# An encoder block's expert down projection: expert values as the stationary operand, output by model dimension in two passes

## The chip, the cores and the metric

The kernel runs on one core of a Trainium2 chip, in one launch. TensorE (PE) multiplies: a stationary operand of 128x128 is loaded, a moving operand of up to 512 columns streams through it, and the sums are kept in PSUM, eight banks of 512 fp32 per partition. VectorE (DVE), ScalarE (ACT) and GpSimd (POOL) do the elementwise work, SyncE (SP) issues the DMAs. The engines run on their own and meet at semaphores. The metric is the device time of one execution in microseconds (us).

## The reference, cut to what matters

The block takes x, 256 tokens of 2048 values in float32. A token mixer (two attention branches with gates) adds to x and gives x1. Then comes the expert channel mixer: each token picks, in 8 heads, 16 of 16,384 experts by product keys, and adds the chosen experts' values weighted by a gate and by the GELU of the dot product with the expert's `u`. Last is an RMS norm over the 2048 values of a token.

```python
def block_fn(args):
    tb, ib, gb = args
    u = expert_u[ib]
    a = jax.nn.gelu(jnp.einsum('thkd,td->thk', u, tb), approximate=False)
    vv = expert_v[ib]
    return jnp.einsum('thk,thkd->td', (gb * a).astype(vv.dtype), vv)
...
x = x + peer_ffn(h, peer_wq, peer_keys, peer_u, peer_v)
return rms_norm(x, norm_final_g)
```

The kernel computes the expert mixer densely: all 16,384 dot products for every token (stage `u`), times a gate that is zero for the experts that a token did not choose, then the product with all expert values (stage `down`).

## The kernel before, in words

The work is a chain of stages of matrix products: qk, v, gate, o, out, pq, u, down. Every stage streams its weights from HBM in chunks of 128 partitions by 1024 fp32 (512 KB), in the order of one ring that goes through all stages: SP loads chunk c into `raw` (four slots, once the lo of chunk c-4 is done), ACT casts it to `hi` (four slots, `hi_of`, L523), DVE subtracts to get the remainder `lo` (two slots, `lo_of`, L808: it waits for hi and for the use of chunk c-2), and PE multiplies and counts `chunk_used`. Operands are fp32r, a reduced form of fp32, and full precision is made of three products: hi x hi, hi x lo and lo x hi. The engines' loops step over bodies of four chunks; a body's four steps s = 0 to 3 are unrolled, and `Fori` loops over the bodies.

Stages qk, v, gate, out and u have the weight as the stationary operand and the activations as the moving one (`products`, L1313 and L1320). The moving operand holds 256 tokens' hi and lo side by side, 512 columns. For each of a chunk's eight 128-wide pieces there is one matmul of hi with all 512 columns ("highs") and one of lo with the 256 hi columns ("lows"). Even chunks do their highs first, odd ones their lows. The upper half of a bank is copied by ACT into `upper` and DVE adds the two halves (`sum_of`, L814; `normed_sum_of`, L819). Stage pq (`added`, L1343) takes three matmuls of 256 columns per piece.

Stage down is built the other way. Chunk (j, half) holds, for the 128 experts of group j, 1024 of the 2048 output values. The activations `act[:, j, :]` are the stationary operand: ACT casts them to `act_hi` (L773), DVE subtracts `act_lo` (L1270), once per two chunks. The weights hi and lo stream, 512 columns at a time (`down`, L1574): per chunk, two token tiles tt x three products x two column halves, 12 matmuls of 512 columns. The output, 256 tokens by 2048 values, fills all eight banks over the whole stage. The banks are opened by eight matmuls with zeros (L1566) while PE waits for the first `act_lo`. The last two chunks are done token tile by token tile; PE waits for both lo's first.

After that DVE adds x1 from HBM bank by bank (L1290), ACT squares a token tile with its sum along the free axis (L794), DVE and ACT make the reciprocal root of one number per token (L1295, `rsqrt_of`), and DVE multiplies by it and by the gain, which has been spread over the partitions by a 1 MB DMA in the middle of down (L1300). SP stores in four DMAs (L451).

For that x1 must be in token-major layout. It is made in the other one (model dimension in the partitions), so in stage pq PE turns it with 32 transposes, four behind each second chunk from the third body on (`squares_and_turns`, L1510), ACT copies them (`turned`, L709), and SP stores the result to HBM behind all pq loads (L431). The load back (L439) goes out when u is over and its `move` operand is free. In pq DVE also ranks the key scores (`rank`, L1107 to L1121) and splits the next operand (`split_h2`, L1095), after a norm (`norm2`, L1084 to L836) and GpSimd's multiply by it (`xr`, L483).

Of the kernel before, what the change touches and what calls it, by code (L numbers as in the profile page):

```python
# [94 lines left out]
TURN_BANKS = (2, 3, 4)  # L95
TURNS = len(TURN_BANKS)
TURN0 = 2 * BODY
# [90 lines left out]
def build(nc, A, out):  # L188
    with ExitStack() as ctx:
# [24 lines left out]
        def small(name, shape, dt=F32):  # L214
# [22 lines left out]
        one_j = [small(f"one_j{i}", [P, 2, P]) for i in range(2)]  # L237

        zero = nc.alloc_sbuf_tensor_at("zero", [P, 512], BF16, offset=ident_at)

        act_hi = [at(f"act_hi{i}", one_at + i * KB, [P, T], F32R) for i in range(2)]
        act_lo = [at(f"act_lo{i}", one_at + (2 + i) * KB, [P, T], F32R) for i in range(2)]
# [29 lines left out]
        x1_nat = at("x1_nat", ARENA + 32 * KB, [P, TT, D])  # L272
# [26 lines left out]
        x2 = at("x2", MOVE + 14 * KB, [P, TT, D])  # L299

        g_final = at("g_final", ARENA, [P, D])
        squares = at("squares", ARENA + 8 * KB, [P, D])
        y = at("y", ARENA + 16 * KB, [P, TT, D])
# [4 lines left out]
        x1_dram = nc.dram_tensor("x1_scratch", [P, TT * D], F32)  # L308
# [19 lines left out]
        raw_hi, raw_ready = sem("raw_hi"), sem("raw_ready")  # L328
        rstd_done, rstd_turned, rstd_kept = sem("rstd_done"), sem("rstd_turned"), sem("rstd_kept")
# [11 lines left out]
        x1_turned, x1_copied, x1_out = sem("x1_turned"), sem("x1_copied"), sem("x1_out")  # L341
# [10 lines left out]
        zero_ready, down_done = sem("zero_ready"), sem("down_done")  # L352
        x2_in, g_final_in, x2_ready, x2_sq, y_ready, y_out = (
            sem("x2_in"), sem("g_final_in"), sem("x2_ready"), sem("x2_sq"), sem("y_ready"), sem("y_out"))
# [11 lines left out]
        def _(sp):  # L366
# [24 lines left out]
            sp.dma_start(sinks[:], spread(A["sink_a"], A_Q)).then_inc(const_in, 16)  # L391

# [46 lines left out]
            sp.dma_start(x2[:].rearrange("p a d -> p (a d)"), x1_dram.ap()).then_inc(x2_in, 16)  # L439
            with sp.Fori(1, CHUNKS["down"] // BODY // 2) as it:  # L440
                for s in range(BODY):
                    load("down", it, s)
            sp.wait_ge(act_lo_ready, 40)
            sp.dma_start(g_final[:], spread(A["g_final"], D)).then_inc(g_final_in, 16)
            with sp.Fori(CHUNKS["down"] // BODY // 2, CHUNKS["down"] // BODY) as it:
                for s in range(BODY):
                    load("down", it, s)
            for n in range(2 * TT):
                sp.wait_ge(y_ready, n + 1)
                tt, half = n // 2, slice(n % 2 * D // 2, (n % 2 + 1) * D // 2)  # L450
                sp.dma_start(out[tt * P:(tt + 1) * P, half], y[:, tt, half]).then_inc(y_out, 16)  # L451
            sp.wait_ge(y_out, 16 * 2 * TT)
# [3 lines left out]
        def _(pool):  # L456
# [48 lines left out]
            pool.wait_ge(act_ones, TT * PH + 3)  # L505
            nc.gpsimd.memset(zero[:], 0.0).then_inc(zero_ready, 1)

            pool.wait_ge(experts_ready, 1)
            with pool.Fori(0, PAIRS // BODY) as it:
                for s in range(BODY):  # L510
                    pool.wait_ge(one_j_ready, it * BODY + (s + 1))
                    g = gate_t[:, bass.ds(it * 2 * BODY + 2 * s, 2)].unsqueeze(2).to_broadcast([P, 2, P])
                    nc.gpsimd.tensor_tensor(one_j[s % 2][:], one_j[s % 2][:], g, ALU.mult).then_inc(one_j_gated, 1)  # L513


        @block.scalar
        def _(a):
# [165 lines left out]
            a.wait_ge(const_in, 16 * 3)  # L683
# [14 lines left out]
            def keep_h2(it, s):  # L698
                k = it * BODY + s - TURN0
# [3 lines left out]

            def turned(it, s):
                k = it * BODY + s - TURN0
                if s % 2 and 0 <= k < KT:
                    n = k // 2
                    a.wait_ge(x1_turned, n + 1)
                    nc.scalar.copy(x1_nat[:, n // 4, (n % 4) * 512:(n % 4) * 512 + 512], ps[TURN_BANKS[n % TURNS]][:]  # L709
                                   ).then_inc(x1_copied, 1)  # L710

# [16 lines left out]
            left = run(a, body, "pq", (root2, 0), (keep_h2, 0), (turned, 3), (keep_scores, 3), (keep_top, 4),  # L728
# [42 lines left out]
            def act_hi_of(j, r):  # L771
                a.wait_ge(chunk_used, j * 2 + CHUNK0["down"] - 2 + RAW)
                nc.scalar.copy(act_hi[r][:], pick1(act, j)).then_inc(act_hi_ready, 1)  # L773

            a.wait_ge(gated, PAIRS + 2)
            act_hi_of(0, 0)

            def down(it, last=False):
                c0 = CHUNK0["down"]
                for s in range(BODY):  # L780
                    if not (last and s >= 2):
                        hi_of(c0, it, s + 2)
                    if s % 2 == 0 and not (last and s == 2):
                        act_hi_of(it * 2 + s // 2 + 1, (s // 2 + 1) % 2)
            with a.Fori(0, CHUNKS["down"] // BODY - 1) as it:
                down(it)
# [880 lines left out]
```

## Time and profile before

| | |
|---|---|
| time, median of 3 runs | 2279.6 us (2277.62 to 2280.28) |
| the profiled execution | 2278.16 us, of which the span of its instructions is 2276.2 us |
| granted TensorE clock, mean | 0.997 |
| PE, PE weight loads | busy 2240.5 us (98%), 1957.0 us (86%) |
| DVE, ACT, POOL | busy 1521.4 us (67%), 1053.1 us (46%), 157.8 us (7%) |
| DMA | 415.73 MB, 183 GB/s over the span |

Busy time is the union of an engine's instructions; matmuls are pipelined, so a matmul's own duration is longer than the distance to the next one, and the pace is read from the starts. The granted clock is TensorE's share of 2.4 GHz. An idle time in brackets is the time an engine waited before an instruction, with the releaser that came last. In the chain of waits each piece is work that the piece behind it waited for. L12 is line 12 of the kernel.

### The profile page before, as it was taken

The numbers are of one execution on the slowest core, as the hardware profiler recorded it, in microseconds if no ns is written. First come the engines' busy times: TensorE is split into PE (matmuls) and PEld (weight loads), VectorE is DVE, ScalarE is ACT, GpSimd is POOL, SyncE is SP. The second block draws the span as 40 slices with busy tenths as digits, with TensorE's granted clock in tenths as the row PEclk, the third lists the DMA queues.
The fourth block names the chain that finished last, engine by engine and source line by source line (L and its number), as shares of the span: only waits on it lengthen the run. The fifth ranks groups of instructions, "written<-read, shape, count | busy, mean of one in ns | idle before, by whom it ended". The sixth has DMA issues, their size and how long they took to land.

```text
span 2276.2 us, 40524 instructions
## 1 busy us (share of the span) xinstructions
PE 2240.5 (98%) x12484; PEld 1957.0 (86%) x12484; DVE 1521.4 (67%) x2471; ACT 1053.1 (46%) x1539; POOL 157.8 (7%) x194
## 2 busy tenths in 40 slices
PE   7999999999999999999999999999999999999997
PEld 6888888889899988888888888888888888888885
DVE  5555566667768888879999998555555555555555
ACT  5444454446455544454444444444444444444443
POOL 0000000000002221121111111000000000000000
PEclk9999999999999999999999999999999999999998
DMA  6655544445564655554454444556555556666664
GB/s 219 232 188 190 177 164 157 150 146 213 183 205 149 204 177 183 180 180 163 160 166 159 164 162 161 192 185 221 193 193 191 193 191 210 194 193 193 193 193 139
DMA packets 114701, 415.73 MB, mean 183 GB/s; under 512 B 12974, under 2 KB 15662, under 8 KB 114022
## 3 DMA queue, kind: packets, MB, share of 16 engines
q1 hardware_dynamic: 114662, 415.23, 54.8%
q8 instruction: 22, 0.36, 0.1%
q14 instruction: 17, 0.14, 0.0%
HBM read 410.94 MB, written 4.24 MB: 182 GB/s over the span
## 4 chain that ended last, share of the span: by engine, by line
PE 97%; DVE 2%; DMA 0%; issue 0%; ACT 0%; DVEq 0%; SPq 0%; ACTq 0%
PE ps L1313 36%; PE ps L1574 30%; PE ps L1320 19%; PE ps L1343 7%; PE ps L1551 3%; PE ps L1418 1%; PE ps L1436 1%; DVE lo L808 1%; PE ps L1427 0%; DMA x_t<-x_t 0%; PE ps L1521 0%; DVE y L1300 0%; PE ps L1510 0%; DMA raw<-w_qk 0%; PE ps L1409 0%
## 5 line engine op out<-in xcount | busy, mean ns | idle before, releaser
L808 DVE TENSOR_TENSOR lo<-raw,hi 128x1024 fp32r<-128x1024 f32 x760 | 933.1, 1228 | 646.9 <-PE ps L1574 335.1
L1313 PE MATMUL ps<-move,hi 128*128 128x512 f32 x3584 | 886.8, 395 | 10.7 <-ACT hi L523 9.9
L523 ACT CAST hi<-raw 128x1024 fp32r<-128x1024 f32 x760 | 791.5, 1047 | 211.8 <-DMA raw<-w_down 110.9
L1313 PEld LDWEIGHTS ps<-move,hi 128*128 128x128 f32 x3584 | 653.8, 189 | 133.4 <-issue 9.9
L1320 PE MATMUL ps<-move,lo 128*128 128x256 f32 x3584 | 490.7, 286 | 5.9 <-DVE lo L808 5.0
L1320 PEld LDWEIGHTS ps<-move,lo 128*128 128x128 f32 x3584 | 467.6, 192 | 30.2 <-DVE lo L808 8.3
L531 ACT COPY upper<-ps 128x256 f32<-128x256 f32 x224 | 83.5, 373 | 582.9 <-PE ps L1313 582.9
L1574 PE MATMUL ps<-hi,act_hi 128*128 128x512 f32 x1024 | 315.5, 389 | 1.6 <-DVE lo L808 1.5
L1574 PE MATMUL ps<-lo,act_hi 128*128 128x512 f32 x1024 | 315.3, 389 | 0.0
L1574 PE MATMUL ps<-hi,act_lo 128*128 128x512 f32 x1024 | 315.2, 389 | 0.0
L1574 PEld LDWEIGHTS ps<-hi,act_hi 128*128 128x128 f32 x1024 | 192.0, 188 | 42.3 <-DVE lo L808 1.9
L1574 PEld LDWEIGHTS ps<-lo,act_hi 128*128 128x128 f32 x1024 | 192.2, 188 | 40.0
L1574 PEld LDWEIGHTS ps<-hi,act_lo 128*128 128x128 f32 x1024 | 192.2, 188 | 39.9
L773 ACT CAST act_hi<-act 128x256 fp32r (+1 forms) x128 | 52.2, 408 | 195.0 <-PE ps L1574 195.0
L513 POOL TENSOR_TENSOR one_j<-one_j,gate_t 128x256 f32<-128x256 f32 x128 | 78.5, 614 | 337.9 <-DVE one_j L1216 337.9
L1343 PE MATMUL ps<-move,hi 128*128 128x256 f32 x512 | 96.2, 286 | 3.5 <-DVE lo L808 3.5
L1223 DVE TENSOR_TENSOR act<-act,ps 128x256 f32 (+1 forms) x128 | 95.4, 745 | 0.0
L1343 PEld LDWEIGHTS ps<-move,hi 128*128 128x128 f32 x512 | 80.9, 192 | 4.0 <-DVE lo L808 4.0
L1551 PE MATMUL ps<-one_j,one_i 128*128 128x128 f32 x512 | 77.8, 274 | 0.1
L1551 PEld LDWEIGHTS ps<-one_j,one_i 128*128 128x128 f32 x512 | 72.5, 191 | 5.4 <-issue 0.5
L1343 PE MATMUL ps<-move,lo 128*128 128x256 f32 x256 | 72.4, 283 | 0.0
L1343 PE MATMUL ps<-att,hi 128*128 128x256 f32 x384 | 69.8, 284 | 0.0
(171 smaller groups left out, 1193.5 us busy)
## 6 DMA issues: line engine op xcount, KB each, us to landing
raw<-w_u SPq DMA_DIRECT2D x256, 512.0 KB, 3.3
raw<-w_down SPq DMA_DIRECT2D x256, 512.0 KB, 4.1
raw<-w_qk SPq DMA_DIRECT2D x68, 512.0 KB, 3.3
raw<-w_gate SPq DMA_DIRECT2D x64, 512.0 KB, 3.3
raw<-w_out SPq DMA_DIRECT2D x32, 512.0 KB, 3.3
raw<-w_pq SPq DMA_DIRECT2D x32, 512.0 KB, 3.4
raw<-w_v SPq DMA_DIRECT2D x28, 512.0 KB, 3.3
raw<-w_o SPq DMA_DIRECT2D x24, 512.0 KB, 3.3
```

The lines of the kernel that those rows point to most:

```text
L513: nc.gpsimd.tensor_tensor(one_j[s % 2][:], one_j[s % 2][:], g, ALU.mult).then_inc(one_j_gated, 1)
L523: nc.scalar.copy(hi[slot][:], raw[slot][:]).then_inc(hi_ready, 1)
L531: nc.scalar.copy(upper[e][:], ps[e][:, T:2 * T]).then_inc(upper_ready, 1)
L773: nc.scalar.copy(act_hi[r][:], pick1(act, j)).then_inc(act_hi_ready, 1)
L808: nc.vector.tensor_tensor(lo[s % LOS][:], raw[s % RAW][:], hi[s % RAW][:].bitcast(F32), ALU.subtract).then_inc(lo_ready, 1)
L1223: nc.vector.tensor_tensor(a2, a2, ps[2 + s % 2][:, 0:2 * P].rearrange("p (u j) -> p u j", u=2), ALU.mult).then_inc(gated, 1)
L1313: ins = nc.tensor.matmul(ps[bank][:], hi[slot][:, col:col + P], m, start=begins, stop=ends)
L1320: ins = nc.tensor.matmul(ps[bank][:, 0:T], lo[lslot][:, col:col + P], m[:, 0:T], start=False, stop=False, skip_group_check=True)
L1343: ins = nc.tensor.matmul(ps[bank][:, 0:T], w[:, col:col + P], x, start=begins, stop=ends)
L1418: ins = nc.tensor.matmul(ps[banks + g][:, u * T:(u + 1) * T], q_now[:, g, u * P:(u + 1) * P], k(g), start=True, stop=True)
L1551: ins = nc.tensor.matmul(ps[2 + s % 2][:, u * P:(u + 1) * P], one_i[:, u, :], one_j[s % 2][:, u, :], start=True, stop=True)
L1574: ins = nc.tensor.matmul(ps[4 * tt + 2 * (s % 2) + c][:], a[:, tt * P:(tt + 1) * P], w[:, c * 512:(c + 1) * 512], start=False, stop=stop, ...
```

## The change: what it does

In stage down the weights become the stationary operand, and the activations the moving one, as in stage u. The output is by model dimension: bank d holds 128 output values by 512 columns, and 16 tiles are needed, so the stage runs in two passes of 128 chunks over all experts, one for each half of the model dimension; the host orders `w_down` for that. A chunk now has 8 highs of 512 and 8 lows of 256 columns, each into its own bank. The activations of an expert group are cast and split in both passes, once per chunk (`act_now`, four slots). The last two chunks of a pass run bank by bank (`last_body`); then ACT copies the bank's upper half, DVE adds the halves and x1 (`keep_tiles`). The second pass starts behind that, bank by bank. x1 stays in its layout, so the transposes, their copies and the zero matmuls go, and the store of x1 moves ahead, between the loads of pq's second and third body. The final norm works in that layout: squares on ACT, summed over the partitions by PE with a matrix of ones, the first pass's eight tiles folded by GpSimd, the reciprocal root over 256 columns in all partitions, the gain as an ACT scale in place, and the last multiply in three DVE parts and one on GpSimd. The gain is now 8 KB, loaded at the start.

The core of the diff:

```diff
@@ loads
-            with sp.Fori(1, CHUNKS["pq"] // BODY) as it:
+            for s in range(BODY):
+                load("pq", 1, s)
+            sp.wait_ge(x1_ready, KT)
+            sp.dma_start(x1_dram.ap(), flat(x1[:])).then_inc(x1_out, 16)
+            with sp.Fori(2, CHUNKS["pq"] // BODY) as it:
                 for s in range(BODY):
                     load("pq", it, s)
-            sp.wait_ge(x1_copied, 8)
-            sp.dma_start(x1_dram.ap(), x1_nat[:].rearrange("p a d -> p (a d)")).then_inc(x1_out, 16)
...
@@ GpSimd
+            pool.wait_ge(x2_sq, 1)
+            for n in (4, 2, 1):
+                nc.gpsimd.tensor_tensor(sq2[:, 0:n, :], sq2[:, 0:n, :], sq2[:, n:2 * n, :], ALU.add).then_inc(sq_folded, 1)
+                pool.wait_ge(sq_folded, {4: 1, 2: 2, 1: 3}[n])
+            pool.wait_ge(rstd2_ready, 1)
+            pool.wait_ge(x2_scaled, 1)
+            nc.gpsimd.tensor_tensor(x2[:, 0:4, :], x2[:, 0:4, :], rstd2[:].unsqueeze(1).to_broadcast([P, 4, T]), ALU.mult
+                                    ).then_inc(y_pool, 1)
...
@@ ScalarE
+            def keep_tiles(half):
+                for d in range(KT // 2):
+                    n = half * KT // 2 + d
+                    a.wait_ge(tile_done, n + 1)
+                    if n >= 2:
+                        a.wait_ge(x2_ready, n - 1)
+                    nc.scalar.copy(upper[d % 2][:], ps[d][:, T:2 * T]).then_inc(tile_upper, 1)
+                    if half and d:
+                        square_tile(d - 1)
...
+            down(HALF - 1, 0, last=True)
+            for s in range(2):
+                hi_of(CHUNK0["down"], HALF, s)
+                act_hi_of(HALF, s, s)
+            keep_tiles(0)
+            down(HALF, 1)
+            a.wait_ge(x2_ready, KT // 2)
+            nc.scalar.activation(sq2[:], x2[:, 0:KT // 2, :], ACT.Square).then_inc(x2_sq, 1)
...
@@ VectorE
+            def down(it, half, last=False):
                 for s in range(BODY):
                     if not (last and s == 3):
                         lo_of(CHUNK0["down"], it, s + 1)
-                    if s % 2 == 0 and not (last and s == 2):
-                        act_lo_of(it * 2 + (s // 2 + 1), (s // 2 + 1) % 2)
+                        act_lo_of(it, s + 1, (it - HALF * half) * BODY + s + 1)
+            def add_x1(n):
+                v.wait_ge(tile_added, n + 1)
+                nc.vector.tensor_tensor(x2[:, n, :], x2[:, n, :], upper[n % 2][:], ALU.add).then_inc(x2_ready, 1)
+            def keep_tiles(half):
+                for d in range(KT // 2):
+                    n = half * KT // 2 + d
+                    v.wait_ge(tile_upper, n + 1)
+                    nc.vector.tensor_tensor(upper[d % 2][:], ps[d][:, 0:T], upper[d % 2][:], ALU.add).then_inc(tile_added, 1)
+                    add_x1(n)
...
+            keep_tiles(0)
+            lo_of(CHUNK0["down"], HALF, 0)
+            act_lo_of(HALF, 0, 0)
...
+            keep_tiles(1)
+            v.wait_ge(sq_summed, 8)
+            did(nc.vector.tensor_scalar(mean2[:], ps[0][:, 0:T], 1.0 / D, EPS, ALU.mult, ALU.add))
+            wait()
+            rsqrt_of(mean2[:], work2[:], rstd2[:], 3)
+            v.sem_inc(rstd2_ready, 1)
+            for q in range(1, 4):
+                v.wait_ge(x2_scaled, max(1, 4 * q - 4 + 1))
+                part = x2[:, 4 * q:4 * q + 4, :]
+                nc.vector.tensor_tensor(part, part, rstd2[:].unsqueeze(1).to_broadcast([P, 4, T]), ALU.mult).then_inc(y_dve, 1)
...
@@ TensorE
-                k = it * BODY + s - TURN0
-                if s % 2 and 0 <= k < KT:
...
-                        ins = nc.tensor.transpose(ps[TURN_BANKS[n % TURNS]][:, k * P:(k + 1) * P],
-                                                  x1[:, n % 4 * 4 + k, n // 4 * P:(n // 4 + 1) * P], ident[:])
...
+            def down_chunk(it, s, first=None):
+                if s % 2:
+                    chunk_there(it, s)
+                    for d in range(8):
+                        lows(s, d)
+                    for d in range(8):
+                        ins = highs(s, d)
+                else:
+                    pe.wait_ge(hi_ready, it * BODY + (CHUNK0["down"] + s + 1))
+                    pe.wait_ge(act_lo_ready, it * BODY + (s + 1))
+                    for d in range(8):
+                        if first:
+                            pe.wait_ge(tile_added, d + 1)
+                        highs(s, d, begins=first is not None)
+                    chunk_there(it, s)
+                    for d in range(8):
+                        ins = lows(s, d)
+                ins.then_inc(chunk_used, 1)
+            def last_body(it, half):
+                down_chunk(it, 0)
+                down_chunk(it, 1)
+                chunk_there(it, 2)
+                chunk_there(it, 3)
+                for d in range(8):
+                    highs(2, d)
+                    ins2 = lows(2, d)
+                    lows(3, d)
+                    ins = highs(3, d, ends=True)
+                    ins.then_inc(tile_done, 1)
+                    if half and d >= 3:
+                        sum_squares(d - 3)
+                pe.wait_ge(tile_done, 8 * half + 8)
+                pe.sem_inc(chunk_used, 2)
+            def sum_squares(d):
+                if d == 0:
+                    pe.wait_ge(sq_folded, 3)
+                    pe.wait_ge(tile_added, KT // 2 + 1)
+                    nc.tensor.matmul(ps[0][:, 0:T], ones[:], sq2[:, 0, :], start=True, stop=False)
+                pe.wait_ge(x2_sq, d + 2)
+                ins = nc.tensor.matmul(ps[0][:, 0:T], ones[:], sq3[d % 4][:], start=False, stop=d == 7)
+                ins.then_inc(sq_summed, 1)
...
@@ host
-        "w_down": np.ascontiguousarray(f["peer_v"][0].reshape(NK, NK, 2, CW).transpose(1, 2, 0, 3).reshape(-1, P, CW)),
+        "w_down": np.ascontiguousarray(f["peer_v"][0].reshape(NK, NK, 2, CW).transpose(2, 1, 0, 3).reshape(-1, P, CW)),
```

## Rows read from the trace of the kernel before

**Rows 1.** The page, part 1: span, then busy time by engine.
```profile
span 2276.2 us, 40524 instructions
...
PE 2240.5 (98%) x12484; PEld 1957.0 (86%) x12484; DVE 1521.4 (67%) x2471; ACT 1053.1 (46%) x1539; POOL 157.8 (7%) x194
```

**Rows 2.** The page, part 4: the chain that ended last, shares by line.
```profile
PE ps L1313 36%; PE ps L1574 30%; PE ps L1320 19%; PE ps L1343 7%; PE ps L1551 3%; PE ps L1418 1%; PE ps L1436 1%; DVE lo L808 1%; PE ps L1427 0%; DMA x_t<-x_t 0%; PE ps L1521 0%; DVE y L1300 0%; PE ps L1510 0%; DMA raw<-w_qk 0%; PE ps L1409 0%
```

**Rows 3.** Busy time in stretches: length, PE, PEld, DVE, ACT, POOL, clock, DMA share, GB/s.
```profile
1415.00:1555.00 140.00, 140.00 (x806) 123.73 (x805) 79.22 (x103) 68.19 (x100) 0.00 (x0) 1.00 0.56 187
1565.00:2255.00 690.00, 690.00 (x3045) 571.31 (x3044) 353.10 (x381) 305.07 (x379) 0.00 (x0) 1.00 0.60 195
800.00:977.00 177.00, 177.00 (x982) 152.27 (x981) 147.77 (x326) 83.28 (x122) 36.61 (x30) 1.00 0.55 181
```

**Rows 4.** The chain in time, stages u and down: start us, us, what.
```profile
1415.32 3.65 PE ps L1313 x16
...
1554.48 3.65 PE ps L1313 x16
1564.18 691.23 PE ps L1574 x3048
2256.88 3.02 PE ps L1574 x12
```

**Rows 5.** The page, part 5: groups of instructions, count, busy us, mean ns.
```profile
L531 ACT COPY upper<-ps 128x256 f32<-128x256 f32 x224 | 83.5, 373 | 582.9 <-PE ps L1313 582.9
...
L1270 DVE TENSOR_TENSOR act_lo<-act,act_hi 128x256 fp32r<-128x256 f32 x128 | 53.7, 420 | 2.3 <-ACT act_hi L773 2.3
```

**Rows 6.** Timeline at the end of down: start us, us, instruction, idle before.
```profile
2254.79 0.61 PE L1574 MATMUL ps<-hi,act_lo 128*128 128x512 f32 x2
2255.51 1.23 DVE L808 TENSOR_TENSOR lo<-raw,hi 128x1024 fp32r<-128x1024 f32 x1 [1.50 <-PE ps L1574]
```

**Rows 7.** Stretches around two idle times of PE, columns as in rows 3.
```profile
41.90:45.80 3.90, 0.00 (x0) 0.00 (x0) 3.65 (x7) 1.96 (x3) 0.00 (x0) 1.00 0.57 222
45.90:49.30 3.40, 3.40 (x12) 3.11 (x13) 1.80 (x3) 0.00 (x0) 0.00 (x0) 0.50 0.55 182
...
696.60:699.30 2.70, 0.00 (x1) 0.00 (x0) 2.70 (x3) 2.45 (x5) 2.70 (x2) 1.00 0.00 0
```

**Rows 8.** The chain in time, first norm and what follows.
```profile
39.77 1.76 DVE work L825
...
43.25 0.44 DVE rstd_in L836
...
45.86 2.07 PE ps L1320 x8
47.93 4.41 PE ps L1313 x16
```

**Rows 9.** Timeline in pq, DVE and GpSimd side by side.
```profile
696.73 5.88 DVE L808 TENSOR_TENSOR lo<-raw,hi 128x1024 fp32r<-128x1024 f32 x2
...
693.47 11.40 POOL L483 TENSOR_TENSOR xr<-x,rstd 128x1024 f32<-128x1024 f32 x4 [15.97 <-DVEq L1089]
```

**Rows 10.** Timeline of the tail: the last DVE instructions.
```profile
2270.61 2.48 DVE L1300 SCALAR_TENSOR_TENSOR y<-x,stat,g_final 128x1024 f32<-128x1024 f32 x2
```

**Rows 11.** The chain in time, stage pq.
```profile
686.66 0.43 PE ps L1498 x2
...
750.74 5.75 PE ps L1343 x48
757.37 5.76 PE ps L1343 x48
763.57 5.75 PE ps L1343 x48
```

**Rows 12.** Timeline of DVE in a pair of chunks of pq with transposes.
```profile
753.72 1.23 DVE L808 TENSOR_TENSOR lo<-raw,hi 128x1024 fp32r<-128x1024 f32 x1 [0.40 <-PE ps L1343]
```

**Rows 13.** DMA issues: queue, count, KB each, median us to landing.
```profile
x_scratch<-x_nat SPq DMA_DIRECT2D x1, 2048.0 KB, 9.5
```

More of the change, by code:

```diff
@@ L237, in build @@
         one_j = [small(f"one_j{i}", [P, 2, P]) for i in range(2)]
-        zero = nc.alloc_sbuf_tensor_at("zero", [P, 512], BF16, offset=ident_at)
-        act_hi = [at(f"act_hi{i}", one_at + i * KB, [P, T], F32R) for i in range(2)]
-        act_lo = [at(f"act_lo{i}", one_at + (2 + i) * KB, [P, T], F32R) for i in range(2)]
+        g_final = small("g_final", [P, KT])
+        act_now = [at(f"act_now{i}", (one_at, MOVE + 16 * KB)[i // 2] + i % 2 * 2 * KB, [P, 2 * T], F32R) for i in range(ACTS)]
         qk = at("qk", ARENA, [P, N_QK, T])
@@ L438, in _ @@
             sp.wait_ge(move_free, 1)
-            sp.dma_start(x2[:].rearrange("p a d -> p (a d)"), x1_dram.ap()).then_inc(x2_in, 16)
-            with sp.Fori(1, CHUNKS["down"] // BODY // 2) as it:
+            sp.dma_start(flat(x2[:]), x1_dram.ap()).then_inc(x2_in, 16)
+            with sp.Fori(1, CHUNKS["down"] // BODY) as it:
                 for s in range(BODY):
                     load("down", it, s)
[L443 to L452, printed above, removed]
+            for n, (ready, count) in enumerate(((y_pool, 1), (y_dve, 1), (y_dve, 2), (y_dve, 3))):
+                sp.wait_ge(ready, count)
+                part = slice(4 * n, 4 * n + 4)
+                sp.dma_start(out[:, part, :], x2[:, part, :]).then_inc(y_out, 16)
+            sp.wait_ge(y_out, 16 * 4)
         @block.gpsimd
@@ L727, in keep_top @@
                                    .rearrange("p t a k -> p t (a k)"), idx_now[e][:]).then_inc(top_kept, 1)
[L728 removed]
+            left = run(a, body, "pq", (root2, 0), (keep_h2, 0), (keep_scores, 3), (keep_top, 4),
                        carried=left, carry=True, peel=CHUNKS["pq"] // BODY)
@@ L787, in _ @@
[L787 to L796 removed]
+                        hi_of(CHUNK0["down"], it, s + 2)
@@ new lines, in _ @@
+            ins.then_inc(x2_scaled, 1)
+            with a.Fori(HALF + 1, 2 * HALF - 1) as it:
+                down(it, 1)
+            down(2 * HALF - 1, 1, last=True)
+            nc.scalar.preload_act_table(ACT.Sqrt)
+            keep_tiles(1)
+            square_tile(KT // 2 - 1)
+            for n in range(KT // 2, KT):
+                scale_tile(n)
+                if n == KT - 2:
+                    a.wait_ge(inv_ready, 3)
+                    nc.scalar.activation(rstd2[:], work2[:], ACT.Sqrt).then_inc(root_ready, 1)
@@ L1591, in _, with highs @@
-            with pe.Fori(0, last) as it:
-                down_body(it, range(BODY))
-            down_body(last, range(2))
-            down_there(last, 2)
-            down_there(last, 3)
-            for tt in range(TT):
-                down(2, tt, last=True)
-                down(3, tt, last=True).then_inc(down_done, 1)
+            def highs(s, d, begins=False, ends=False):
+                return nc.tensor.matmul(ps[d][:], hi[s % RAW][:, d * P:(d + 1) * P], act_now[s % ACTS][:], start=begins, stop=ends)
@@ L1602, in spread @@
+            for half in range(2):
+                it0 = half * HALF
+                down_chunk(it0, 0, first=half)
+                for s in range(1, BODY):
+                    down_chunk(it0, s)
+                with pe.Fori(it0 + 1, it0 + HALF - 1) as it:
+                    for s in range(BODY):
+                        down_chunk(it, s)
+                last_body(it0 + HALF - 1, half)
+            for d in range(5, 8):
+                sum_squares(d)
 def spread(ap, n):
```

171 lines of the change are left out of this document (65 added, 106 removed).

## The prediction

> **What bounds the kernel now.** I read the page's busy shares first: TensorE is busy for 98% of a span of 2276.2 us [rows 1]. Then the chain that ended last: its four largest lines are all matmuls, and the down stage's, L1574, holds 30% [rows 2]. So a stage is priced by the pace of its matmuls plus the gaps between them. Last the stage windows: in the old down stage PE is busy in all 690 of 690 us while VectorE (DVE) is busy in 353, about half [rows 3]. The edits that matter are those that change the pace of the matmuls, or open a place where PE waits for another engine.
>
> **The pace of the products.** A chunk of down streams 6,144 columns either way: 12 matmuls of 512 before, 8 of 512 and 8 of 256 after. The old pace: 3048 matmuls, 254 chunks, in 691.23 us [rows 4], 0.2268 us each and 2.721 us a chunk. The new order of work stands in the old trace under another name: `products` in the u stage issues the same 8 highs and 8 lows per chunk in the same alternation (highs and lows of an even chunk, lows and highs of the odd one), with the same shapes. There 25 pairs of chunks lie between the highs at 1415.32 and those at 1554.48 [rows 4]: 139.16 / 50 = 2.783 us a chunk. The difference of 0.062 us is four more matmuls at some 13 to 15 ns beyond their columns (512 columns at 2.4 GHz are 0.2133 us, the old pace 0.2268). 256 chunks x 0.062 = **+15.8 us**. The floor: if the highs ran at the old 0.2268 instead of the u stage's 3.65/16 = 0.228 [rows 4], 256 x 8 x 0.0014 = 2.9 us less; the ceiling is the row itself.
>
> The Trainium skill puts less on an extra matmul: "TensorE: Matmul & The Clock Gate", section "Back-to-back issue gap", gives columns over the clock plus 2.5 ns for an isolated one. By that the four extra ones cost an estimated 0.010 us a chunk and 2.6 us in all, in place of 15.8. The old down stage's own 0.2268 us is 13 ns above the columns, so I go by the rows; no run yet shows the new kernel's pace.
>
> The other engines keep up with that pace: ACT casts one `act_now` more per two chunks, DVE subtracts one more (0.42 us [rows 5]). DVE has lo (1.23) and act_lo (0.42) per 2.78 us, 59%; the plain u stage at 57% [rows 3] ran without gaps. Nothing for that.
>
> **The head of a last body.** The last two chunks of a pass run bank by bank, so PE waits for lo of the last chunk, whose buffer came free only with the chunk before. Before: the last old matmul started at 2255.02 (the second of the pair at 2254.79), the next at 2256.88 rather than 2255.25, a gap of 1.63 us under lo [rows 6]. After, that happens in both passes, and act_lo is queued behind lo on DVE: 1.63 + 0.34 each (0.42, overlapping 0.08). 2 x 1.97 - 1.63 = **+2.3 us** (2 to 3).
>
> **Between the passes.** New: PE waits for the first act_lo of pass two, which DVE issues only after all eight `keep_tiles` steps and one lo. Queued behind it on PE are all products of pass two. With t=0 at the first matmul of the last body, a tile is four matmuls, 5.57/8 = 0.696 us. ACT sees the first tile some 0.35 after its issue and copies it in 0.37 [rows 5], so DVE begins near 1.45. Per tile DVE does two 0.42-us adds, the second dependent on the first: 0.80 to 0.91, more than the 0.696 of a tile. I take 0.85: the last add ends near 8.3. Then lo 1.23 and act_lo 0.34: PE restarts near 9.9, where its products ended at 5.57. **+4.3 us** (2.5 if DVE kept PE's pace, 6 with more latency). That idle is like the one at 41.9 to 45.8, after which the granted clock stood at 0.50, 1.2 GHz, to 49.3; an idle of 2.7 us near 697 left it at 1.00 [rows 7]. The price at the low level: 8 lows in 2.07 where (5.57 - 3.65)/2 = 0.96 is usual, and 16 highs in 4.41 where 3.65 is [rows 4, 8]: **+1.9 us** (0 to 1.9). At the start of down the zero matmuls go, and some 2.5 us without PE work stay, nearer the 2.7: nothing.
>
> **GpSimd beside DVE.** In pass two GpSimd folds `sq2` (1024, 512 and 256 elements). Its `xr` multiply of 1024 elements and DVE's lo slowed each other: two lo's took 5.88 us with their wait, four multiplies 11.40 [rows 9]. Two or three lo's will be 1 to 2 us late against a slack of 2.78 - 1.77 = 1.0 us: **+1.0 us** (0 to 3.5). The Square and eight scalings on ACT are some 5.5 us between two hi casts, which run up to three chunks (8.3 us) ahead: nothing.
>
> **The tail.** Before: from the last two chunks' start at 2256.88 to the end of the span, 19.3 us; the last DVE instruction ends at 2273.09 and the span ends 3.1 us later [rows 1, 4, 10]. After, with t=0 at the same place: four tiles to 2.8; then behind each tile a sum of squares, an fp32 matmul in two instructions, 0.43 us [rows 11], the first of them double. That puts the last tile at 7.8, its copy, two adds and Square (0.37, three at some 0.42, and latencies) at 9.9, the sum with DVE at 10.7. Then the mean, 0.42, and over 256 elements, where the old tail had one, reciprocal, root and four dependent steps: 3.9 in the first norm, from 39.77 to 43.69 [rows 8], with hand-overs near 15.2. Three DVE multiplies of 1024 elements (1.23) and GpSimd's (2.4 to 3.4), slowing each other as in [rows 9]: 5.9 us, 21.1; output 3.1: 24.2. 24.2 - 19.3 = **+4.9 us** (2.5 without the mutual slowing, 8 with more latency at each of some twelve hand-overs).
>
> **What pq gives back.** Eight groups of four transposes go. A pair of chunks takes 757.37 - 750.74 = 6.63 us with them and 6.20 without [rows 11]. DVE there waits only 0.40 for PE in such a pair [rows 12], so 6.23 is the new pace: 8 x 0.40 = **-3.3 us** (0 to -3.5). ACT's eight copies hide already. SP issues the x1 store earlier, past 24 pq loads that now queue behind it; it took 9.5 us to land [rows 13]. It would go out near 682, and its loads are wanted from 697 on, where PE waits for DVE anyway [rows 9]: nothing, and up to 2 us if that cover were gone. The small g_final load falls in SP's idle time at the start; the 1 MB one in down goes, and PE did not wait for it.
>
> **The sum.** 15.8 + 2.3 + 4.3 + 1.9 + 1.0 + 4.9 - 3.3 = **+26.9 us**. The profiled execution took 2278.16 us (span 2276.2 and 2.0 around it), so 2305.1; the median before is 1.4 above that execution, so **2306.5 us** beside 2279.6.
>
> **Rivals.** *Cheap joints*: DVE keeps PE's pace between the passes, the clock stays up, GpSimd costs nothing and the tail is short: 12.9 + 2 + 2.5 + 2.5 - 3.5 = +16.4, 2296. For it: every term is a chain of estimated latencies. Against: two 0.42-us adds do not fit into 0.696. *Dear joints*: the upper ends, 15.8 + 3 + 6 + 1.9 + 3.5 + 8 = +38, 2318; for it the number of new hand-overs. *Columns alone*: 6,144 columns cost the same in either shape, so the pace term is nothing: 26.9 - 15.8 = +11.1, 2291. Against it stand 25 pairs of equal length in the u stage. (With the Trainium skill's 2.5 ns, as above, it would be an estimated 2293.) *DVE-bound chunks*: lo of odd chunks comes late all along, as where u's first part took 177 us for 982 matmuls, 5.77 a pair of 32, at a DVE share of 148/177, 83% [rows 3]; 0.10 us a chunk, +26 more, 2333. Against: 59% here. *The other side, banks*: the 13 ns belong to matmuls that return to a PSUM bank just written, not to the number of matmuls; the new loop visits eight banks in turn. Then a chunk would take its columns, 2.56 us: 256 x (2.56 - 2.721) = -41 in place of +15.8, -30 in all, 2249. It decides from a chunk under 2.678, where 256 x 0.043 pays the other +11.1. Against: the old down loop already alternates two banks and pays the same 13 ns as the u stage, which stays in one.
>
> **How the numbers follow.** Forecast, 2300 to 2313: 0.60. Cheap joints 0.17, dear joints 0.09, columns alone 0.05, DVE-bound 0.04, banks 0.05. The range 2293 to 2318 takes in the first three, less a few hundredths at their edges. A measurement of this kernel can tell about 0.2% from no change, 4.6 us. Faster needs the banks: 0.05. Within 0.2% nothing lands but a mixture of columns alone and cheap joints: 0.02. Slower: 0.93.
>
> **What would show it.** In the changed profile: the chain's product pairs at 5.57 us in down (5.44 would be columns alone, 5.12 banks); a PE gap of some 4 us in the middle of down, ended by act_lo, with a half-clock stretch behind it; gaps near 2 us at the head of both last bodies; lo's above 2 us beside GpSimd's `sq2`; some 24 us from the last two chunks' start to the end; pairs of 6.23 all through pq. The forecast is wrong if the pace of a pair is off by 0.05 (6 us), or the span grows by less than 17.

## The result and the profile after

The changed kernel takes **2311.4 us**, the median of 4 runs (2310.82 to 2312.43), beside 2279.86 (4 runs, 2277.62 to 2280.28) for the kernel before: a ratio of 1.0140 [1.0128, 1.0153], 31.5 us more. 2306.5 was forecast, with a range of 2293 to 2318. The profiled execution took 2310.96 us with a span of 2308.7, 32.5 more than before's span. The shares that answer to [rows 1, 2], the page's parts 1 and 4, look almost as before, so they don't show where the time went:

```profile
span 2308.7 us, 43301 instructions
...
PE 2262.4 (98%) x13486; PEld 2013.7 (87%) x13486; DVE 1578.3 (68%) x2616; ACT 1102.8 (48%) x1695; POOL 166.9 (7%) x197
...
PE ps L1354 35%; PE ps L1593 20%; PE ps L1361 19%; PE ps L1596 11%; PE ps L1384 7%; PE ps L1582 2%; PE ps L1477 1%; PE ps L1459 1%; DVE lo L839 1%; PE ps L1468 0%; PE ps L1552 0%; DMA x_t<-x_t 0%; DVE act_now L1302 0%; DVE move L892 0%; DMA raw<-w_qk 0%
```

TensorE (PE) is busy for 22 us more, and its idle time grew from 35.7 to 46.3 us. The chain in time (start us, us, what) shows both. First pq, then the joint of u and down, a plain stretch of down, the joint of the passes, and the last body. Before's answer is [rows 4, 11], and this piece of its pq:

```profile
710.91 5.76 PE ps L1343 x48
```

After:

```profile
698.46 4.42 PE ps L1384 x24
...
709.74 5.98 PE ps L1384 x48
...
741.10 5.74 PE ps L1384 x48
...
747.28 5.83 PE ps L1384 x48
...
753.56 5.75 PE ps L1384 x48
...
778.36 1.85 PE ps L1354 x8
...
1560.46 2.82 PE ps L1593 x8
1563.28 2.70 PE ps L1596 x16
...
1571.55 3.65 PE ps L1593 x16
1575.20 1.91 PE ps L1596 x16
...
1905.55 3.65 PE ps L1593 x16
...
1924.24 3.75 PE ps L1593 x8
1927.99 2.94 PE ps L1596 x16
1930.92 3.65 PE ps L1593 x16
...
2281.36 0.47 PE ps L1593
```

L1593 is the highs (512 columns) and L1596 the lows (256). From the highs at 1571.55 to those at 1905.55 there are 60 pairs of chunks in 334.00 us, 5.567 each; the same 16 and 16 matmuls take longer only behind a joint. The stretches of time say why (columns as in [rows 3]; the value behind the five busy times is the granted clock):

```profile
698.50:701.90 3.40, 3.40 (x18) 3.40 (x19) 3.40 (x3) 0.00 (x0) 3.40 (x2) 0.57 0.48 154
1557.90:1560.40 2.50, 0.17 (x1) 0.00 (x0) 1.27 (x4) 1.67 (x5) 0.00 (x0) 1.00 0.55 118
1560.50:1563.90 3.40, 3.40 (x12) 2.83 (x13) 1.28 (x2) 2.13 (x4) 0.00 (x0) 0.65 0.98 419
1565.00:1910.00 345.00, 345.00 (x1985) 304.90 (x1985) 193.57 (x248) 168.59 (x248) 0.00 (x0) 1.00 0.58 190
1920.50:1924.20 3.70, 0.09 (x1) 0.00 (x0) 3.60 (x9) 3.12 (x6) 0.00 (x0) 0.89 0.00 0
1924.30:1931.00 6.70, 6.70 (x26) 5.88 (x27) 2.57 (x4) 1.21 (x2) 0.00 (x0) 0.56 0.47 159
2279.50:2281.30 1.80, 0.04 (x1) 0.00 (x0) 1.56 (x2) 0.00 (x0) 0.00 (x0) 1.00 0.00 0
2281.40:2284.80 3.40, 3.40 (x12) 2.97 (x13) 1.27 (x3) 1.07 (x3) 0.00 (x0) 0.55 0.00 0
```

Four times TensorE stands for 1.8 to 3.7 us (in pq from 695.7 to 698.4) and then starts at its 1.2 GHz level, a granted clock of 0.55 to 0.65 over the stretches shown. Before, [rows 7] had one such place, at 45.9, and the changed kernel has that one too.

**Where the 32.5 us are.** The first product of down starts 3.7 us earlier, at 1560.46, not 1564.18 (0.9 of it stood already at the end of pq's first wait, at 698.46, not 699.33). From there to the last two chunks' start it is 2281.36 - 1560.46 = 720.9 us, where before it was 692.7: +28.2. From there to the end it is 27.3 us against 19.3: +8.0. And 28.2 + 8.0 - 3.7 = 32.5.

### The profile page after: what moved, and what is told of

Its sections match the earlier page's. It is cut to its first block, busy times and chain, and to the rows that moved or that the text cites. A ratio compares the mean times of both kernels' runs of the same rounds, so it can differ in the third digit from the quotient of the medians.

```text
span 2308.7 us, 43301 instructions
## 1 busy us (share of the span) xinstructions
PE 2262.4 (98%) x13486; PEld 2013.7 (87%) x13486; DVE 1578.3 (68%) x2616; ACT 1102.8 (48%) x1695; POOL 166.9 (7%) x197
## 4 chain that ended last, share of the span: by engine, by line
PE 96%; DVE 2%; issue 0%; DMA 0%; ACT 0%; DVEq 0%; SPq 0%; ACTq 0%
PE ps L1354 35%; PE ps L1593 20%; PE ps L1361 19%; PE ps L1596 11%; PE ps L1384 7%; PE ps L1582 2%; PE ps L1477 1%; PE ps L1459 1%; DVE lo L839 1%; PE ps L1468 0%; PE ps L1552 0%; DMA x_t<-x_t 0%; DVE act_now L1302 0%; DVE move L892 0%; DMA raw<-w_qk 0%
## 5 line engine op out<-in xcount | busy, mean ns | idle before, releaser
L1593 PE MATMUL ps<-act_now,hi 128*128 128x512 f32 x2048 | 497.2, 393 | 10.7 <-DVE act_now L1302 10.7
L1593 PEld LDWEIGHTS ps<-act_now,hi 128*128 128x128 f32 x2048 | 377.7, 189 | 84.7 <-DVE lo L839 4.4
L1596 PEld LDWEIGHTS ps<-act_now,lo 128*128 128x128 f32 x2048 | 267.4, 193 | 11.8 <-DVE act_now L1302 0.3
L1596 PE MATMUL ps<-act_now,lo 128*128 128x256 f32 x2048 | 270.6, 284 | 0.1
L1302 DVE TENSOR_TENSOR act_now<-act,act_now 128x256 fp32r<-128x256 f32 x256 | 109.9, 429 | 0.0
L772 ACT CAST act_now<-act 128x256 fp32r (+1 forms) x256 | 102.3, 400 | 0.0
L733 ACT ACTIVATE upper<-upper 128x256 f32<-128x256 f32 x91 | 38.3, 421 | 49.9 <-DVE upper L845 48.2
```

The costliest lines, as they stand in the source:

```text
L772: nc.scalar.copy(act_now[s % ACTS][:, 0:T], pick1(act, j)).then_inc(act_hi_ready, 1)
L1302: nc.vector.tensor_tensor(act_now[s % ACTS][:, T:2 * T], pick1(act, j), act_now[s % ACTS][:, 0:T].bitcast(F32), ALU.subtract).then_inc(act ...
L1593: return nc.tensor.matmul(ps[d][:], hi[s % RAW][:, d * P:(d + 1) * P], act_now[s % ACTS][:], start=begins, stop=ends)
L1596: return nc.tensor.matmul(ps[d][:, 0:T], lo[s % LOS][:, d * P:(d + 1) * P], act_now[s % ACTS][:, 0:T], start=False, stop=False, skip_group ...
```

## The experiments

Each kernel was timed beside the kernel before. "After" stands for the changed kernel, 2311.4 us, and a ratio is to the kernel before. The distance to after joins two sets of timings, in which the kernel before itself read 2278.78 to 2279.86, so it is good to about 1 us; what an edit did in its place is read from the traces.

**e1: the pace.** After, with each high of down cut into two matmuls of 256 columns. The two halves of a bank begin their sums separately, so the run is read for its pace alone.

```
-  return nc.tensor.matmul(ps[d][:], hi[..][:, d * P:(d + 1) * P], act_now[..][:], start=begins, stop=ends)
+  for half in range(2):
+      cut = slice(half * T, (half + 1) * T)
+      ins = nc.tensor.matmul(ps[d][:, cut], hi[..][:, d * P:(d + 1) * P], act_now[..][:, cut], ...)
+  return ins
```

> The changed kernel, with each high of 512 columns cut into two matmuls of 256 (act_hi, then act_lo, into the two halves of the bank): 6,144 columns a chunk as before, 24 matmuls in place of 16. Theory (each matmul costs 13 to 14 ns beyond its columns, whatever its shape): 24 x 0.1196 = 2.870 us a chunk, pairs of 5.74 us in place of 5.567, 256 x 0.087 = 22 us more than the changed kernel, near 2333 us. Rival 1 (columns alone set the pace): pairs stay at 5.57, 2311 us. Rival 2 (the 13 ns come from coming back to a PSUM bank just written): with two matmuls in a row into each bank the pace would fall off only on every second one; pairs of some 5.65, near 2322 us.

Measured: 2335.15 us (2334.58 to 2337.34), ratio 1.0248 [1.0231, 1.0265], 23.7 above after. Its chain in down (L1595 highs, L1600 lows):

```profile
1700.22 3.84 PE ps L1595 x32
1704.06 1.92 PE ps L1600 x16
1705.98 3.84 PE ps L1595 x32
```

48 matmuls of 256 columns take 5.76 us, 0.1200 each, where 256 columns at 2.4 GHz are 0.1067. So 13 ns go with each matmul of 256 columns, as they do with each of 512 before, and they do so in eight banks in turn. Columns alone (no change) and the banks fall. Each matmul that e1 added came with a weight load of its own (15534 of either in its profile), so the run doesn't tell what the matmul costs from what its load costs.

**e2: zero matmuls at the joints.** After, with short runs of matmuls on a zero bf16 tile put back at three places: 18 ahead of down, 26 ahead of pass two, 14 at each last body (in both passes).

```
+                for n in range(14):
+                    nc.tensor.matmul(ps[n % 8][:, 0:T], zero[:, 0:P], zero[:], start=False, stop=False, ...)
...
+            pe.wait_ge(zero_ready, 1)
+            for n in range(18):
+                nc.tensor.matmul(ps[2 + n % 6][:, 0:T], zero[:, 0:P], zero[:], start=True, stop=True)
...
+                    pe.wait_ge(tile_added, 1)
+                    for n in range(26):
+                        nc.tensor.matmul(ps[0][:, 0:T], zero[:, 0:P], zero[:], start=True, stop=True)
```

> The changed kernel, with matmuls by a zero operand put where PE waits: 18 at the start of down, 14 ahead of the last chunk in both last bodies, 26 between the passes. They add nothing to the result. Theory: in the profile after, the granted clock fell to 0.50 behind three idle times of PE, of 2.5 us at the start of down, 3.8 us between the passes and 2.0 us ahead of the last body, and the work done at the low level took 1.65, 3.3 and 1.6 us longer; with the zeros no fall in down, 6.5 us less, near 2305 us, the idle times themselves as before. Rival (the clock falls there for another reason, or the falls are cheap because PE waits for others in those stretches): the clock falls as before, or the time stays within 1.5 us of 2311.

Measured: 2306.36 us (2305.56 to 2307.25), ratio 1.0122 [1.0105, 1.0139], 5.0 below after. Its stretches, which answer to after's at 1560.50 and 1924.30:

```profile
1560.70:1564.10 3.40, 3.40 (x22) 3.05 (x22) 1.65 (x3) 2.20 (x4) 0.00 (x0) 1.00 1.00 419
...
1924.00:1930.00 6.00, 6.00 (x35) 5.27 (x34) 3.06 (x6) 2.45 (x4) 0.00 (x0) 1.00 0.71 249
```

The products start about as late as in after, but at clock 1.00: what goes is the price of the clock, and the waits stay. In the traces the start of down gave 1.5 us, the joint of the passes 2.7 and the second last body 1.6; 5.8 of the 6.5 expected. The zero matmuls that I had priced at nothing when the change took them away at the start of down were worth the 1.5 us there, beside an execution whose clock fell. The first highs behind the wait are slow at full clock too, 2.08 us for eight where 1.85 is usual:

```profile
1560.73 2.08 PE ps L1597 x8
```

**e3: the joint of the passes.** After, with the first act_lo of pass two ahead of the eight `keep_tiles` steps on DVE.

```
+            act_lo_of(HALF, 0, 0)
             ...
-            act_lo_of(HALF, 0, 0)
```

> The changed kernel, with one DVE instruction moved: the first act_lo of pass two is issued ahead of the eight keep_tiles steps instead of behind them and behind lo. Theory (PE's 3.8 us between the passes are DVE's order, not the emptying of the banks): PE starts pass two at once in banks 0 to 4, follows DVE's adds in banks 5 to 7, and waits for lo at the first lows; the largest gap falls to about 1.4 us, 2.2 us are saved, and the clock stays up for 3.3 us more: some 5.5 us less than the changed kernel, near 2306 us. Rival (the emptying of the banks is the limit): PE restarts bank by bank at DVE's 0.80 us a tile, the restart is 0.4 us earlier and the time stays within 1 us of 2311.

Measured: 2307.11 us (2305.31 to 2307.76), ratio 1.0123 [1.0106, 1.0140], 4.3 below after. Its timeline there (in brackets the idle time of the engine before, and what ended it):

```profile
1922.77 2.09 PE L1593 MATMUL ps<-act_now,hi 128*128 128x512 f32 x8 [0.30 <-PE ps L1593]
...
1925.38 1.21 PE L1596 MATMUL ps<-act_now,lo 128*128 128x256 f32 x8 [0.52 <-DVE lo L839]
```

The highs go on 0.30 us behind the last product, at full clock; the lows then wait for lo, which is still behind the eight steps. So the gap was the order of DVE's queue. From the first last body's head to pass two's sixth chunk it is 3.1 us less than in after, although in this execution the clock fell at that head (0.50 from 1916.04 to 1919.46), where after's had not: those two chunks took 7.2 us instead of 5.65. Another 1.6 of the 4.3 are luck: the second last body, where after's clock fell, ran at full clock here, and down began 0.3 later. pq ran at full clock too, and PE then stands for lo behind the second chunk:

```profile
706.41 0.39 PE L1384 MATMUL ps<-move,hi 128*128 128x256 f32 x1 [0.80 <-DVE lo L839]
```

**e4: the folds on GpSimd.** After without the three folds of `sq2`; the norm then leaves out the squares of seven of the sixteen tiles, so this is a run for the trace.

```
-            for n in (4, 2, 1):
-                nc.gpsimd.tensor_tensor(sq2[:, 0:n, :], sq2[:, 0:n, :], sq2[:, n:2 * n, :], ALU.add)...
...
-                    pe.wait_ge(sq_folded, 3)
```

> The changed kernel without GpSimd's three folding adds of sq2, so that the squares of seven of the sixteen tiles are left out of the norm. Theory (GpSimd and DVE slow each other): the gap of 1.2 us in the fourth chunk of pass two goes, act_lo and lo there are back at 0.42 and 1.23 us from 2.61 and 2.31; 1.2 us less than the changed kernel, near 2310 us, to be read in the trace rather than in the time. Rival (ACT's Square and eight scalings in that place hold up the next hi and act_now): the gap stays at about 1.2 us, with hi or act_now as its releaser.

Measured: 2308.85 us (2308.67 to 2309.61), ratio 1.0132 [1.0115, 1.0149], 2.5 below after. Ahead stands after's timeline with the folds, behind it the same place of this kernel (its L1299 and L836 are act_lo and lo):

```profile
1936.11 6.05 POOL L515 TENSOR_TENSOR sq<-sq 128x1024 f32<-128x1024 f32 x3 [526.44 <-ACT sq L812]
1936.71 2.61 DVE L1302 TENSOR_TENSOR act_now<-act,act_now 128x256 fp32r<-128x256 f32 x1
1939.25 2.31 DVE L839 TENSOR_TENSOR lo<-raw,hi 128x1024 fp32r<-128x1024 f32 x1
...
1939.38 1.88 PE L1593 MATMUL ps<-act_now,hi 128*128 128x512 f32 x7 [1.05 <-DVE act_now L1302]
```

```profile
1938.11 0.42 DVE L1299 TENSOR_TENSOR act_now<-act,act_now 128x256 fp32r<-128x256 f32 x1
1939.77 1.23 DVE L836 TENSOR_TENSOR lo<-raw,hi 128x1024 fp32r<-128x1024 f32 x1 [1.24 <-PE ps L1590]
```

With GpSimd's folds beside it an act_lo of 0.42 us takes 2.61 and PE waits 1.05; without them nothing is late, although ACT's Square and scalings still run there. It is GpSimd, not ACT. From the first product of pass two to its sixth chunk's highs it is 17.8 us (1925.67 to 1943.46) against 19.5 in after (1924.24 to 1943.71): 1.7 less, the gap and smaller waits behind it. The rest of the 2.5 is not the folds': this execution's last body ran at full clock (1.6 less), and its first product of down started 1.4 later.

**e5: the tail.** After, with the fourth 1024-element multiply on DVE instead of GpSimd, and SP's stores waiting for DVE's four parts in their order. These are two changes in one run.

```
-            for n, (ready, count) in enumerate(((y_pool, 1), (y_dve, 1), (y_dve, 2), (y_dve, 3))):
+            for n, (ready, count) in enumerate(((y_dve, 1), (y_dve, 2), (y_dve, 3), (y_dve, 4))):
...
-            nc.gpsimd.tensor_tensor(x2[:, 0:4, :], x2[:, 0:4, :], rstd2[:]..., ALU.mult).then_inc(y_pool, 1)
...
-            for q in range(1, 4):
+            for q in range(4):
```

> The changed kernel, with GpSimd's quarter of the last multiply given to DVE and the four stores in the order in which DVE finishes. Theory (in the profile after, DVE and GpSimd wait for each other in the last multiply, 5.6 us for DVE's three parts, and SP's first store waits for GpSimd, so that all four leave within 2.2 us and land one behind the other, 5.0 us behind the last DVE instruction): four parts at 1.15 us from 2298.0, the last done near 2302.7, the stores leaving as they come, the last landing 3.1 us later: the tail is 2.5 to 3 us shorter, 2308.5 us. Rival (the stores are bound by their own transfer, some 1.3 us each, and the order is nothing): they leave 2 us earlier and the tail is 1 us shorter at most, 2310.5 us.

Measured: 2307.28 us (2306.26 to 2307.72), ratio 1.0123 [1.0108, 1.0139], 4.1 below after. First after's tail, then this kernel's:

```profile
2297.99 5.64 DVE L1342 TENSOR_TENSOR x<-x,rstd 128x1024 f32<-128x1024 f32 x3
2298.03 3.38 POOL L519 TENSOR_TENSOR x<-x,rstd 128x1024 f32<-128x1024 f32 x1 [355.87 <-issue]
2301.44 2.88 SPq L450 DMA_DIRECT2D out<-x  x4
```

```profile
2296.67 4.63 DVE L1338 TENSOR_TENSOR x<-x,rstd 128x1024 f32<-128x1024 f32 x4
2297.92 3.74 SPq L450 DMA_DIRECT2D out<-x  x4
```

Four multiplies on one engine take 4.63 us, less than three beside GpSimd's one (5.64). The first store leaves 1.25 us behind the first multiply's start instead of 3.45, because SP no longer waits for GpSimd's part first. From the multiplies' start to the end of the span: 2304.8 - 2296.7 = 8.1 against 10.7. Of these 2.6 us 1.0 is the multiplies', and 1.6 the stores': the span ends 3.5 us behind DVE's last instruction instead of 5.1. The rival's 1 us at most falls. The other 1.5 come from a last body that this time ran at full clock.

**e6: the transposes back.** After, with eight groups of four transposes of x1 and their copies put back in pq. Nothing reads what they make.

```
+                    for k in range(4):
+                        ins = nc.tensor.transpose(ps[2 + n % 3][:, k * P:(k + 1) * P],
+                                                  x1[:, n % 4 * 4 + k, n // 4 * P:(n // 4 + 1) * P], ident[:])
```

> The changed kernel with the 32 transposes of x1 and ACT's eight copies put back into pq (their result is stored nowhere). Theory (pq's pairs of chunks are 6.64 us with a turn and some 6.2 without): 8 x 0.4 = 3.3 us slower, 2314.7 us, with pairs of 6.63 to 6.64 between 705 and 757 us. Rival (the pairs are bound by DVE there, the turn was hidden): pairs as in the changed kernel, 2311.4 us.

Measured: 2313.13 us (2312.54 to 2313.34), ratio 1.0148 [1.0133, 1.0164], 1.7 above after. Its chain in pq (L1560 is the transposes):

```profile
738.93 5.75 PE ps L1393 x48
744.68 0.44 PE ps L1560 x4
...
745.56 5.76 PE ps L1393 x48
```

The pair is 6.63 again, where after has 6.18 and 6.28 by turns (741.10, 747.28, 753.56). From the end of the first wait to the same chunk it is 58.34 us (700.50 to 758.84) against 55.10: 3.2 us in the trace. The time shows 1.7 and the spans 2.2, and that is the joints again: here the first products of down (8 highs in 2.08 us) and the second last body ran at full clock, worth 1.5 and 1.6 us, where some 2 us came on top ahead of pq's first wait. The size rests on the trace of pq, not on the time.

**e7: the kernel before, its last lo.** Before, with the wait for the last chunk's lo put behind the products that don't need it.

```
-            down_there(last, 3)
...
+                if tt == 0:
+                    down_there(last, 3)
```

> The kernel before, with one wait moved: in the last two chunks PE waits for the last lo behind the first token tile's six matmuls of the third chunk, instead of ahead of them. Theory (the idle 1.63 us of PE at 2255 us are lo's time, and 1.36 us of products that don't need it can lie beside it): PE idle near 0.3 us there, 1.4 us off the span, 2278.4 us, at the edge of what can be measured. Rival (the wait ahead of the third chunk is ended by something else that comes as late): the idle time moves and stays 1.6 us.

Measured: 2277.77 us (11 runs, 2276.38 to 2279.48) against 2278.97, ratio 0.9995 [0.9986, 1.0004]: not told from no change. The trace does show the gap of 1.63 us shrink to 0.2: the product due at 2257.66, behind two of 0.227, starts at 2257.85.

```profile
2257.21 0.61 PE L1574 MATMUL ps<-hi,act_lo 128*128 128x512 f32 x2
2257.85 0.73 PE L1574 MATMUL ps<-hi,act_hi 128*128 128x512 f32 x2
```

Its pq is that of the kernel before. Yet behind pq's first wait the clock fell in this execution as in after's, where it had stood at 1.00 in the profile before. [rows 7] show that wait alone; here is what came behind it, first before, then in this run:

```profile
699.40:702.80 3.40, 3.40 (x29) 3.39 (x29) 3.40 (x3) 0.30 (x1) 3.40 (x2) 1.00 0.44 154
...
700.10:703.50 3.40, 3.40 (x18) 3.40 (x19) 3.40 (x3) 0.00 (x0) 3.40 (x2) 0.57 0.48 154
```

**e8: all joints of the changed kernel.** After, with e2's zero matmuls (not those between the passes), act_lo ahead of lo on DVE in both last bodies, e3's order, the folds on DVE in four steps, one a chunk, and e5's tail.

```
+                    if last and s == 2:
+                        act_lo_of(it, s + 1, (it - HALF * half) * BODY + s + 1)
+                        lo_of(CHUNK0["down"], it, s + 1)
...
+            def fold(s):
+                a, b, n = ((0, 4, 2), (2, 6, 2), (0, 2, 2), (0, 1, 1))[s]
```

> The changed kernel with every joint mended that the runs so far point to: zero matmuls at the start of down and ahead of the last chunks, act_lo ahead of keep_tiles and, in the last bodies, ahead of lo, the squares folded by DVE in four small adds instead of by GpSimd, and the last multiply and the stores as in the run with the tail on DVE. Theory (terms add): start 1.65, two last bodies 0.34 each, restart of pass two with its clock 5, fold 1.2, clock in the last body 1.6, tail 2.7: 12.8 us less than the changed kernel, near 2298.5 us; what is left over the kernel before, some 19 us, is the pace of the products, 15.7, and the longer tail less the transposes. Rival (the terms overlap, since one idle time mended moves the wait to the next): not under 2303 us.

Measured: 2299.7 us (2298.96 to 2300.37), ratio 1.0089 [1.0076, 1.0103], 11.7 below after. At none of down's joints did the clock fall, and between the passes the longest wait left is 0.81, the lows behind lo:

```profile
1923.53 1.21 PE L1606 MATMUL ps<-act_now,lo 128*128 128x256 f32 x8 [0.81 <-DVE lo L835]
```

Its span is 2298.3, 22.1 over before: 712.9 us from the first product of down (1562.13) to the last two chunks (2275.01), +20.2; a tail of 23.3, +4.0; and 2.1 earlier at the start of down. With the joints mended the change is still slower by 20.7 us in time, and the pace is 15.7 of them.

**e9: the kernel before, mended.** The transposes of x1 from three groups moved into pq's first wait, the Sqrt table loaded ahead, and e7's wait.

```
+            nc.scalar.preload_act_table(ACT.Sqrt)
...
+                if it == 1 and s == 2:
+                    pe.wait_ge(x1_ready, KT)
+                    groups = range(TURNS)
```

> The kernel before (activations stationary) with what the runs point to: the wait for the last lo behind the first six products of the third chunk, three of the eight groups of transposes in pq put into the 3.0 us in which PE waits for lo there, and the root's table loaded ahead of the tail. Theory: 1.4 + 3 x 0.44 + 0.4 = 3.1 us less than the kernel before, near 2275.9 us. Rival (PE's idle time in pq is set by a chain through PE itself, and the transposes lengthen it): the pq part gives nothing, near 2277.2 us.

Measured: 2275.47 us (11 runs, 2275.3 to 2276.3) against 2278.78 (14 runs), ratio 0.9986 [0.9977, 0.9995]: faster than both kernels by a little. In its timeline the transposes lie in the wait, which lasts on behind them, and the table load is off the path:

```profile
697.03 1.47 PE L1515 MATMUL ps<-ident,x 128*128 128x128 f32 x12
...
699.91 0.38 PE L1344 MATMUL ps<-move,hi 128*128 128x256 f32 x1 [1.41 <-DVE lo L809]
...
2250.98 1.28 ACT L790 ACT_TABLE_LOAD   x1
```

From the end of pq's first wait to u's first products it is 81.78 us, where before it was 82.84 (699.33 to 782.17). So moving the transposes gave 1.1 in pq, and the rival's nothing falls:

```profile
781.69 1.85 PE ps L1314 x8
```

## Why the prediction was right, and which terms were off

The mechanism held: the larger part is the pace of the products, the rest hangs on the joints. Of the 32.5 us in the spans 26.9 were forecast; the clock's price and the tail's last part were under-sized.

- **The pace, +15.8.** Right. Pairs of 5.567 us against 5.57; over the 254 chunks between the two marks 0.062 each are 15.7. DVE's share was 193.57/345 = 56% (59% forecast), and PE was busy in all of these 345 us, so DVE set nothing. e1 measured the price by itself: 13 ns a matmul, against 13 to 15. The Trainium skill ("TensorE: Matmul & The Clock Gate", section "Back-to-back issue gap") puts 2.5 ns beyond its columns on an isolated one. This case measures five times that.
- **The heads of the last bodies, +2.3.** Right: two gaps of 1.97 us, as forecast, less before's 1.63. With the first last body's shape (its two chunks took 5.65 us, where a pair takes 5.57) it is 2.4.
- **Between the passes, +4.3 of wait.** Nearly right: the last product starts at 1920.19, the next at 1924.24, a gap of 3.8. DVE needs 0.80 us a tile, not 0.85. e3 showed the order on DVE to be the cause.
- **The clock behind that wait, +1.9.** Too small. From 1924.24 to 1930.92 it is 6.68 us where 8 highs and 16 lows take 1.83 + 1.91 at full clock: 2.9. I had priced one stretch like that at 45.9 to 49.3 [rows 7]; here the low level lasted twice as long, to 1930.19. In e7, the kernel before in another execution, it lasted that long at the old place too (44.3 to 51.1).
- **The zero matmuls at the start of down, nothing.** Wrong, the step that failed in kind. Of two idle times in [rows 7], 3.9 us with a fall and 2.7 without, I took the nearer. After 2.4 us the clock fell here: 2.82 + 2.70 instead of 1.83 + 1.91, +1.8. e2 put the zeros back and the fall went, and with it 1.5 of the 1.8. In e6 the clock stayed up there without zeros, so the size is that of this execution.
- **GpSimd beside DVE, +1.0.** Small: a gap of 1.2 by the starts of the matmuls (1.05 in brackets), and another 0.3 as the next lows wait for act_lo (the 8 lows at 1942.50 in the chain), 1.5 in all. e4 removed it with its cause.
- **The sum in down:** 15.7 + 2.4 + 3.8 + 2.9 + 1.8 + 1.5 = 28.1, where the trace has 28.2.
- **The tail, +4.9.** 8.0. 1.6 of it was a last body at the low clock (tile 3's last high starts 4.19 us after the first, usually 2.63) behind its 1.97 us of waiting, and 2.0 the stores: SP waits for GpSimd's part first, so that all four leave within 2.2 us, and the span ends 5.1 us behind DVE's last instruction, not 3.1 [rows 10]. The norm's steps and the multiplies together were 0.4 shorter than forecast. I had priced GpSimd's mutual slowing, but not that its part heads SP's queue. e5 gave back 2.6.
- **pq, -3.3.** -2.9. Right, though 8 x 0.40 are 3.2. The seven pairs with transposes from 710.91 to 757.37 took 46.46 us, after 43.82 (709.74 to 753.56): 2.6, 0.38 each. The first group lay in the stretch ahead of them, from the end of the first wait, which gave 0.3 (11.58 to 11.28). The clock fell there in after, and 24 matmuls took 4.42 us instead of 2.88, but that cost next to nothing: in e3, at full clock, the same stretch takes 11.14 (698.86 to 710.00), because PE then waits for lo.

Of the rivals, *dear joints* had the right direction for the clock and the tail, and landed too high on the wait and GpSimd. *Cheap joints* falls with the clock; *columns alone* and *banks* fall with e1; *DVE-bound* with 56%.

What stays open: why the clock falls behind a short wait and not behind the same wait in another execution. pq's first wait is 2.73 us in both kernels, with the clock at 1.00 behind it before and in e1, e2, e3 and e5, and at 0.50 in after, e4, e6 and e8, but also in e7, whose pq is before's: the change isn't the cause there. The heads of the last bodies are alike in both passes; the clock fell at the second only in after and e1, at the first only in e3, e5 and e6, and at neither in e4. At the start of down it fell in after, e1, e3, e4 and e5, and not in e6. Only behind the long wait between the passes did it fall in each of after, e1, e4, e5 and e6. With one profiled execution a kernel, how often each place is hit isn't known; where it was, it cost 1.5 to 2.9 us on top of the wait in down, and 0.1 in pq. So what the profile of after shows of the clock, and with it part of the distance from 26.9 to 32.5, is that execution's.

## What to carry to other kernels

When a product's operands change places, count the matmuls as well as the columns: with equal columns, four more of them cost 0.06 us a chunk here, and 256 chunks made that half of the loss. Price a place where TensorE stands with its wait and with the slow start behind it, and don't drop a filler as free because one such wait in the trace was harmless. Ahead of a tail, look at which engine's part the store queue waits for first.

## What the runs showed of the hardware

- TensorE's granted clock was 0.55 to 0.65 over the stretches of 3.4 us behind idle times as short as 1.8 us (2279.5 to 2281.3) and 2.5 us (1557.9 to 1560.4), but 1.00 behind 2.7 us in the kernel before (699.40 to 702.80), and behind the 1.8 at the head of the other last body. With matmuls on zeros alone in the waits of down it was 1.00 behind all of them in e2.
- DVE's act_lo took 2.61 us instead of 0.42 beside GpSimd's folds, and three multiplies of 1024 elements took 5.64 us beside one on GpSimd (3.38), while four on DVE alone took 4.63.
- 13 ns per matmul, with its weight load, stood beside the columns at 512 (before) and at 256 columns (e1).
